# Hybrid attention and recurrence layer on 8 cores: tokens loaded transposed, RMS norm applied to the products, first group over four banks

## The edit

The tokens are loaded a second time, transposed, one k of 128 features by 528 tokens at a time (`xT k`, 264 KB), and split from there: ScalarE multiplies by the gain, now one number a partition, and rounds (`hT k`), VectorE makes the low part. No transposes of tokens remain on TensorE. The tokens by rows are still loaded for their squares. The division of the norm goes to the products: for groups by token a scale of the copy out of PSUM; for `hf`, `ikw` a multiplication by R, a tile with each token's factor in all partitions (`mulf i h`, `ikmul`, on VectorE; TensorE makes R by five products, steps `R 0`, `R 1`); for `ak` in the rotation tables (`rotations`, on GpSimd). The tanh of `hf` moves into `spread`. The own tokens' operand is copied together by GpSimd (`ownT`); the rows of own tokens are loaded twice, in both halves of the partitions. The group `hi` runs k by k over four tiles in four open banks (its tile 3 in bank 6, tile 4 in bank 3), its first two weight chunks hold one k each, and the waits for low parts stand between the three products. `kdT`, `piece` and `gated` wait for `kk` (`s_kend`), not for the logarithm. All five tables are written anew.

```diff
-hT 3 0, hT 3 1, hi 3 0-3, hT 0 0, hT 0 1, hi 3 4-5, hi 0 0-2, hT 4 0, hT 4 1, hi 0 3-6, hi 3 6, hi 0 7, hi 3 7
+hi 1 0, hi 3 0-1, hi 1 1, hi 0 0, hi 2 0, hi 0 1-3, hi 1 2, hi 2 1, hi 1 3-4, hi 3 2-3, hi 2 2, hi 0 4, hi 3 4
...
+xT 0, w hi 1, w iq 3, w hi 0, gain, w hi 2, xT 1, xT 2, xT 3, w ikw 0, xT 4, w hi 3, x 4, w hi 4, xT 5, x 3, xT 6
+xT 7, ident, x 0, w iq 2, x 1, w iq 0, w iq 1, x 2, tables, w hf 2, w hf 0, w hf 1, w hq 3, w hf 3, w hq 2, w hq 0
...
+                elif kind == "ownT":
+
+                    for k in range(KC):
+                        hlo.wait(pool, k)
+                    own = slice(OWN0, NT)
+                    pool.tensor_copy(hT_own[:, :, 0:OWN], hT_hi[:, :, own]).then_inc(s_ownT, 1)
+                    pool.tensor_copy(hT_own[:, :, OWN:P], hT_lo[:, :, own]).then_inc(s_ownT, 1)
...
+                    act.activation(hT_hi[:, k, :], xT[:, k, :], ACT.Copy, scale=gain_x[:, k:k + 1]).then_inc(hhi.sem, 1)
...
+                    link(act.activation(f[:, j, :], f[:, j, :], ACT.Tanh, scale=0.5))
...
-                    act.activation(kk[:, :, OWN0 - 1:NT], f[:, :, OWN0 - 1:NT], ACT.Copy, bias=1.0, scale=-1.0)
+                    act.activation(kk[:, :, OWN0 - 1:NT], f[:, :, OWN0 - 1:NT], ACT.Copy, bias=1.0, scale=-1.0)\
+                        .then_inc(s_kend, 1)
...
+                    hhi.wait(dve, k)
+                    dve.scalar_tensor_tensor(out=hT_lo[:, k, :], in0=xT[:, k, :], scalar=gain_x[:, k:k + 1],
+                                             in1=hT_hi[:, k, :].bitcast(F32), op0=ALU.mult, op1=ALU.subtract)\
+                        .then_inc(hlo.sem, 1)
...
+                    dve.tensor_tensor(f[:, i, c], bank(pj, u)[:, 0:HALF], R[:, c], ALU.mult).then_inc(pj.freed(u), 1)
...
-                    pe.wait_ge(s_g, 1)
+                    pe.wait_ge(s_kend, 1)
```

More of the change, by code:

```diff
@@ L114 @@
+probT 3, pv 2, pv 3, pv_own, ag 4-7, asum, o0 0-1, qT ag, mixAT, o0 2, o1 0-1, o0 3, o1 2, o0 4-6, o1 3, o0 7
+o1 4-7
 """
 ACT_PLAN = """
[L116 to L124, removed]
@@ L131 @@
[L131 to L134, removed]
-gated 3, find 6, gated 4, gated 5, take 6, lo aq 2, piece 0, find 7, piece 1, take 7, find 8, take 8, piece 2, qinf
@@ new lines @@
+lo iq 1, own hi, lo iq 0, floor, lo hf 1, lo hf 2, lo hf 0, rope iq, lo hf 3, ikmul, lo hq 0, ikvar, qT iq, iktwo
+lo hq 2, mulf 0 1, kiT, lo hq 1, floor2, index 0, mulf 0 0, lo hq 3, lo ak 0, mulf 1 0, gate 0, mulf 1 1, index 1
+index 2, index 3, summed, mulf 2 0, find 0, gate 1, take 0, mulf 2 1, find 1, take 1, find 2, mulf 3 0, take 2
+mulf 3 1, gate 2, gate 3, lo aq 0, qT hq, find 3, sums, take 3, decays, lo ak 3, find 4, take 4, find 5, take 5
+gated 0, gated 1, find 6, gated 2, take 6, find 7, gated 3, gated 4, take 7, piece 0, find 8, lo aq 2, piece 1
@@ new lines @@
+piece 2, take 8, find 9, piece 3, gated 5, take 9, lo aq 3, piece 4, lo av 0, find 10, piece 5, take 10, find 11
+piece 6, qinf, take 11, find 12, take 12, find 13, take 13, rope aq, find 14, take 14, find 15, take 15, krope 0
+ksplit 0, biases, krope 1, qT aq, lo hg 0, ksplit 1, score 0, krope 2, lo hg 1, ksplit 2, krope 3, lo hg 2, score 1
+ksplit 3, lo hg 3, score 2, score 3, hnorm, lo ag 1, qT hg, lo o1 0, mix 1, lo ag 2, lo o0 0, lo ag 3, own av
+lo o0 3, mixlow 1, attn, lo o0 1, lo o1 1, asum, lo o0 2, qT ag, mix 0, mixlow 0, lo o1 2, lo o1 3, final 0
@@ L206 @@
 HIGH_SLOT, HIGH_TURN, HIGH_FORMER = slots_of(SPLIT)
+FIRST = [c for c in CHUNKS if len(CHUNK_KS[c[0]][c[1]]) == 1]
+WHOLE = [c for c in CHUNKS if c not in FIRST and c[0] != "ikw"]
 class Signal:
@@ L1096, in _, with once @@
         def _(pe):
-            ready, there = set(), set()
-            pe.wait_ge(s_ones, 1)
-            pe.wait_ge(s_gain, 16)
-            for half in range(2):
-                pe.matmul(psum[:, 6 + half, :], ones, gain_x[:, 512 * half:512 * half + 512], start=True, stop=True)\
-                    .then_inc(s_gainx, 1)
+            seen = set()
+            def once(what, wait):
+                if what not in seen:
+                    wait()
+                    seen.add(what)
             def transposes(step, sources):
@@ L1112, in transposes, with three @@
                 ins.then_inc(tr.sem, 1)
-            def three(dst, a_hi, a_lo, m_hi, m_lo, first, last):
-                for i, (a, m) in enumerate([(a_hi, m_hi), (a_hi, m_lo), (a_lo, m_hi)]):
-                    ins = pe.matmul(dst, a, m, start=first and i == 0, stop=last and i == 2)
-                return ins
-            def wait_tokens(tiles, half):
-                for t in tiles:
-                    if (t, half) not in there:
-                        tr.wait_freed(pe, ("hT", t, half))
-                        there.add((t, half))
+            def three(dst, a_hi, a_lo, m_hi, m_lo, first, last, wait_m_lo=None, wait_a_lo=None):
+                pe.matmul(dst, a_hi, m_hi, start=first, stop=False)
+                if wait_m_lo:
+                    wait_m_lo()
+                pe.matmul(dst, a_hi, m_lo, start=False, stop=False)
+                if wait_a_lo:
+                    wait_a_lo()
+                return pe.matmul(dst, a_lo, m_hi, start=False, stop=last)
             def project(g, i, h, k):
@@ L1202, in _ @@
                 elif kind == "index":
-                    if step[1] == 0:
-                        for t in norms:
-                            xn.wait(pe, (t, 1))
                     tr.wait_freed(pe, ("kiT",))
```

289 lines of the change are left out of this document (163 added, 126 removed).

## The computation

```
h = concat(meta, x)                       # 528 x 1024
n = h * rsqrt(mean(h*h) + eps) * mix_norm
proj = n @ w_in                           # 4680 columns: aq ak av ag iq ik iw hq hf hi hg
# A: an indexer (relu(q k) of 8 heads, weighted) scores every causal key; each query keeps
#    the top 128 and attends to them and the 16 meta tokens (8 heads x 64, partial rotary)
# B: HGRN2: f = lb + (1-lb)*sigmoid(hf); S_t = diag(f_t) S_{t-1} + (1-f_t) outer hi_t
#    o_t = S_t^T silu(hq_t)              # 4 heads, key and value dim 128
mixed = concat(rms(A)*silu(ag), rms(B)*silu(hg))
y = rms(h + mixed @ w_out)               # 512 x 1024
```

## The kernel as it stood

| | us |
|---|---|
| runs | 214.99 and 216.97, median 215.98 |
| profiled execution | 214.89 |
| its span, core 1 (slowest) | 212.4 |
| spans of the eight cores | 207.7 to 212.4 |
| TensorE busy | 185.0 |
| VectorE busy | 137.2 |
| ScalarE busy | 103.2 |
| GpSimd busy | 39.0 |

### One profiled run, no edit

One profiled execution on the slowest core, in us unless ns is written; L12 is line 12 of the kernel. 1 busy time (PEld: TensorE's weight loads), 2 busy tenths in 40 slices (PEclk: granted clock), 3 DMA queues, 4 the chain that ended last, 5 costly groups with the idle time before them and its releaser, 6 DMA issues.

```text
span 212.4 us, 2941 instructions; the slowest of 8 cores (207.7 to 212.4 us)
## 1 busy us (share of the span) xinstructions
PE 185.0 (87%) x1066; PEld 153.9 (72%) x1066; DVE 137.2 (65%) x242; ACT 103.2 (49%) x170; POOL 39.0 (18%) x43
## 2 busy tenths in 40 slices
PE   2798999999959999906998999999799999968960
PEld 1365788876948999907997897898587787857740
DVE  0656668517768969989718597898586114664951
ACT  4545684444448357346752044374341557754341
POOL 1412050000020002900044005740510120000021
PEclk9999999999988999975799999999999999975796
DMA  6899941499802063590005230375240384860002
GB/s 154 239 252 317 332 180 54 127 255 289 191 5 99 3 192 104 183 289 28 0 0 132 73 106 18 104 221 176 55 165 0 114 180 136 274 188 0 0 0 49
DMA packets 9358, 28.06 MB, mean 132 GB/s; under 512 B 1905, under 2 KB 2481, under 8 KB 9346
## 3 DMA queue, kind: packets, MB, share of 16 engines
q1 hardware_dynamic: 9218, 27.63, 43.6%
q10 hardware_dynamic: 128, 0.27, 0.7%
HBM read 27.36 MB, written 0.26 MB: 130 GB/s over the span
## 4 chain that ended last, share of the span: by engine, by line
PE 70%; DVE 10%; ACT 5%; DMA 5%; issue 4%; SPq 2%; ACTq 1%; POOL 1%; POOLq 0%; DVEq 0%
PE psum L1116 38%; PE psum L1160 9%; PE psum L1161 8%; DMA w_raw<-w_chunks 5%; PE psum L1111 4%; DVE w_lo L479 2%; PE psum L1200 2%; PE psum L1249 2%; PE psum L1286 2%; PE psum L1235 2%; SPq L494 2%; ACTq L754 1%; ACT w_hi L631 1%; DVE k_raw L1045 1%; PE psum L1305 1%
## 5 line engine op out<-in xcount | busy, mean ns | idle before, releaser
L479 DVE TENSOR_TENSOR w_lo<-w_raw,w_hi 128x1024 fp32r<-128x1024 f32 (+1 forms) x37 | 45.7, 1244 | 17.2 <-ACT w_hi L631 17.1
L631 ACT ACTIVATE w_hi<-w_raw 128x1024 fp32r<-128x1024 f32 (+1 forms) x45 | 46.0, 1043 | 12.5 <-DMA w_raw<-w_chunks 9.8
L1116 PE MATMUL psum<-hT_hi,w_hi 128*128 128x264 f32 (+1 forms) x136 | 41.7, 306 | 0.7 <-ACT k_raw L663 0.5
L1116 PE MATMUL psum<-hT_hi,w_lo 128*128 128x264 f32 (+1 forms) x136 | 40.2, 295 | 0.0
L1116 PE MATMUL psum<-hT_lo,w_hi 128*128 128x264 f32 (+1 forms) x136 | 40.2, 295 | 0.0
L479 POOL TENSOR_TENSOR w_lo<-w_raw,w_hi 128x1024 fp32r<-128x1024 f32 x8 | 19.7, 2468 | 62.0 <-ACT w_hi L631 62.0
L1116 PE MATMUL psum<-w_hi,hT_hi 128*128 128x512 f32 (+1 forms) x64 | 26.7, 417 | 1.9 <-DVE hT_lo L857 1.1
L1116 PEld LDWEIGHTS psum<-hT_hi,w_hi 128*128 128x128 f32 (+1 forms) x136 | 26.1, 192 | 2.8 <-ACT k_raw L663 0.7
L1116 PEld LDWEIGHTS psum<-hT_lo,w_hi 128*128 128x128 f32 (+1 forms) x136 | 26.0, 191 | 1.4
L1116 PEld LDWEIGHTS psum<-hT_hi,w_lo 128*128 128x128 f32 (+1 forms) x136 | 25.9, 190 | 0.7
L1116 PE MATMUL psum<-w_hi,hT_lo 128*128 128x512 f32 (+1 forms) x64 | 25.9, 405 | 0.0
(11 more groups left out here) (187 smaller groups left out, 273.8 us busy)
## 6 DMA issues: line engine op xcount, KB each, us to landing
w_raw<-w_chunks SPq DMA_DIRECT2D x44, 512.0 KB, 5.2
x_t<-tokens SPq DMA_DIRECT2D x3, 512.0 KB, 11.5
x_t<-tokens SPq DMA_DIRECT2D x1, 320.0 KB, 3.1
w_raw<-w_ik SPq DMA_DIRECT2D x1, 288.0 KB, 3.4
kcos<-t_kcos SPq DMA_DIRECT2D x1, 264.0 KB, 4.9
ksin<-t_ksin SPq DMA_DIRECT2D x1, 264.0 KB, 6.1
k_swap<-k_raw ACTq DMA_DIRECT2D x8, 33.0 KB
x_t<-tokens SPq DMA_DIRECT2D x1, 256.0 KB, 10.1
```

The lines of the kernel that those rows point to most:

```text
L479: return eng.tensor_tensor(low_part(c), raw(c), high_part(c).bitcast(F32), ALU.subtract)
L631: act.activation(high_part(c), raw(c), ACT.Copy).then_inc(whi.sem, 1)
L1116: ins = pe.matmul(dst, a, m, start=first and i == 0, stop=last and i == 2)
```

## On the chip

Faster: a run takes 7.4% less time than it did.

| | kernel before | changed kernel |
|---|---|---|
| median of the runs | 216.14 us (10 runs, 214.70 to 218.50) | 200.21 us (11 runs, 198.71 to 204.32) |
| ratio of the runs | | 0.926, 95% interval 0.921 to 0.930 |
| profiled execution | 214.89 us | 203.1 us |
| its spans, slowest core | 212.4 us (core 1) | 201.3 us (core 1) |
| its spans, the other seven | 207.7 to 210.4 us | 194.7 to 197.4 us |

The forecast was 200 us (195.5 to 208).

What follows compares the result with a forecast made beforehand. The prediction took TensorE's one long row of instructions, plus first start, waits and slow clock, as the bound. Terms of -15.5 took 214.89 to 199.4 us; 1.1 for the median gave 200.5, stated as 200 (195.5 to 208).

Steps and rivals of the forecast that it cites:

- First product: Kernel start: TensorE's first product starts at 10.1 us instead of 10.27, -0.2 (bounds -2.0 and +2.0).
- Waits and slow clock at the start: Early products: waits for low halves 1.5 us, six more products at the slow clock 1.2; +2.7 (bounds +0.5 and +6).
- thin cover at 31 us: Own tokens' copies on GpSimd end about 30.5 us, asked for at 31; lateness of 1 to 2 us allowed.
- Transposes: Token transposes: 32 of 40 stood behind the first product; removing 4.4 us, adding five R products at 0.55, gives -3.8.
- Indexer keys: Transposes of indexer keys: the 2.39 us layer-norm wait and slow products behind it go; -3.6 (bounds -4.0 and -1.0).
- ikmul on the path: VectorE's new product ahead of ikT, 0.69 us, partly covered by one hf step; +0.4 with the hand-over.
- Keys' transposes: Wait ahead of the keys' transposes falls from 6.66 to 2.7 us; -4.0 (bounds -6.4 and 0).
- Middle: Between keys' transposes and end: waits of 2.75 us fall to 1.75; -1.0 (bounds -2.7 and +3).
- The danger that the prediction priced here, VectorE: Middle: VectorE, busy 18.5 of 20 us at 80 to 100, gets eight mulf more, 3.4 us.
- End: Behind the last value products: waits 2.46 to 1.0 us, -1.4; clock staying up, -4.2 (bounds -4.2 and 0).
- The prediction's own sign: Expected in the profile after: no idle time of ScalarE for weights that reaches TensorE after 16 us.
- a rival of 204 to 207: Start stays slow at 1.2 GHz, or loads with 2.4 MB more come late, costing 4 to 7 us; chance 0.14.

Runs made afterwards that it cites:

- b1_gain: Changed kernel with its first loads reordered: gain, first weights and token chunks ahead of the 512 KB of w iq 3; 198.79 us.
- a2_end: Changed kernel with its end order undone: asum straight behind pv_own, ag 5 to 7 behind it, no o0 product ahead of mixAT; 203.89 us.
- b3_narrow: Changed kernel reading only 64 of 1024 columns of the tokens by row, 2.2 MB less loaded; 204.72 us, median core 194.4.
- a0_after: The changed kernel unaltered, rerun as the control; 200.84 us, median core 195.3.
- a3_tiles: Changed kernel keeping the transposed loads, but running group hi tile by tile, not chunk by chunk over four open banks; 212.21 us, ratio 0.990.
- b5_early: Changed kernel with hT_own copied in two halves, hi 4 0-1 earlier, and w hf 2, w hf 3 and w hq 0 issued earlier; 198.45 us.

## Looking back

### Why the prediction was right, and where it was not

By its own steps, on core 1, the core of the earlier trace rows:

- **First product**, forecast -0.2, measured +0.96 (10.27 to 11.23). The failing step is the queue's: it took 1288 KB as there at 8.8 us. W hi 0 landed at 9.3 and the gain at 9.8, 7 us after its issue; with both ahead of w iq 3 the product starts at 6.4 to 7.6 (b1_gain). The bound of +2.0 held it.
- **Waits and slow clock at the start**, forecast +2.7, of it 1.5 for waits on low halves and 1.2 for 16 slow products in place of 10. Measured +1.2: waits of 0.8, and 12 slow products, 0.4. The mechanism is right and the sizes are too large. Then come +1.0 for hT_own, which the prediction had named as thin cover at 31 us.
- **Transposes**, forecast -3.8, measured -2.8: 40 of the token transposes' 4.7 us less 1.5 before the first product, with the 0.74 wait, is 4.0 gone; the products for R show as ten instructions, 1.2 us, not five for 0.55.
- **Indexer keys**, forecast -3.6: no wait, 0.35 from the transposes to the next product in place of 1.12, no slow products behind them (0.9 before): -4.1. On core 0 a new wait of 1.15 us for ikT, VectorE's product by R, is this step's "ikmul on the path".
- **Keys' transposes**, forecast -4.0 with 2.7 left: 0.80 and 1.78 are left, 2.6 in all, with 0.34 between the parts. So the waits give -3.7. Their sum is right and the make-up is not: the 0.80 is the hq rows' copy on ScalarE behind spread 3, which the prediction didn't name, and 1.78 is less than its 2 to 3. The slow stretch behind it, which the prediction left as it was, became shorter: TensorE was busy 6.1 us at 0.50 before and 3.3 now, which is another -1.4. Together -5.1.
- **Middle**, forecast -1.0: all of its 2.7 us of waits went and 0.45 came at one f bank, -2.2. The danger that the prediction priced here, VectorE, did not show.
- **End**, forecast -1.4 and -4.2: waits 2.46 to 0.66, -1.8; clock 1.00, ag's transposes 0.84 for 1.76 up to the next instruction (the prediction's 1.97 is the length of the row, with its way through the array), mixAT 0.87 for 1.68, and none of before's 12 slow products, 2.4: -4.1. a2_end brings the low clock back together with the waits, on six of eight cores.
- **Not foreseen**: +6.0 us on core 1, a wait of 2.80 for hf's low weights and 3.2 for the 0.50 behind it, up to 61.6. The prediction's own sign, no idle time of ScalarE for weights that reaches TensorE after 16 us, failed here. The prediction had 2.4 MB more to load as a rival of 204 to 207; the profiled execution's 203.1 is that rival on one core. It has a price of about 1 us on the median core (b3_narrow) and of 0.4 to 6.1 on the latest, though why it falls on one core rather than another isn't known.

The measured terms add up to -10.9, and the spans of core 1 differ by 11.1; another 0.7 lies outside the spans. So the forecast's sum, -15.5, is more than the profiled executions show, -11.8, and meets the medians of the runs, 216.14 to 200.21, -15.9. Part of that is luck. The earlier trace rows were read on the slowest core of one execution, whose clock fell at 190 us for longest; on cores 0, 3, 5 and 7 it kept 1.00, and on core 0 mixAT took 0.87 and the products behind it stood 0.23 apart, so the clock's 4.2 us were not on all cores. The median core gained 13.9 us (a0_after), core 0 of the two profiles 13.4. Most of the rest is that the slowest core of before stands further above its median core, 4.9 us (the median of 11 of its executions beside a0_after) against 2.0 in the changed kernel's 13, which no term of the prediction had.

The Trainium skill, "TensorE: Matmul & The Clock Gate", section "HAM oscillation — how this bites in real kernels", has bursts of products between waits for DMA begin at half rate. The end's waits are for engines and not for DMA; the trace of after, with them shortened, has 1.00 in 190 to 195, and in a2_end, with them back, six cores of eight fell and two did not.

### What to carry to other kernels

A load by columns and an order by columns are one change: with the first alone the start is worse than before (a3_tiles). Judge a load order by the last of the loads that the first instruction waits for, a small one too, and put nothing large in front of it that is needed later. And where the slowest of eight cores is the time, read two cores, the slowest and a middle one: what is seen on the slowest can be an accident of one execution, as core 1's 6.0 us here. A list written by hand should take low halves in the order in which their loads are issued, and issue large loads that are soon asked for ahead of many small ones (w hf 2 in b5_early).
